# A two-layer decoder trunk: the stages after the recurrence joined into one pipeline over tiles

**Profiler page.** One profiled execution on the slowest core, in us unless ns is written; L12 is line 12 of the kernel. 1 busy time (PEld: TensorE's weight loads), 2 busy tenths in 40 slices (PEclk: granted clock), 3 DMA queues, 4 the chain that ended last, 5 costly groups with the idle time before them and its releaser, 6 DMA issues.

```text
span 2833.0 us, 42239 instructions; the slowest of 8 cores (2812.7 to 2833.0 us)
## 1 busy us (share of the span) xinstructions
PE 1865.0 (66%) x13260; PEld 1022.4 (36%) x13260; DVE 1166.6 (41%) x2097; ACT 944.0 (33%) x1956; POOL 866.6 (31%) x1743
## 2 busy tenths in 40 slices
PE   0266666666566666666666566642958888888778
PEld 0134334344344334334344343431423333333333
DVE  0245455455555545545554554530233333333312
ACT  1433444444444444344443443430242111111111
POOL 4023333333333233243333333330312232222213
PEclk9977787787877787788787887755978999999889
DMA  3300000000000000000000000007011112211141
GB/s 72 105 16 16 16 16 1 16 1 1 1 1 1 16 16 1 1 1 16 16 1 1 1 1 1 1 1 185 1 23 23 30 32 37 37 31 30 23 92 80
DMA packets 32759, 68.14 MB, mean 24 GB/s; under 512 B 7200, under 2 KB 7456, under 8 KB 32544
## 3 DMA queue, kind: packets, MB, share of 16 engines
q0 software_dynamic: 20496, 37.82, 8.0%
q1 hardware_dynamic: 12048, 27.62, 3.0%
HBM read 94.86 MB, written 8.39 MB: 36 GB/s over the span
## 4 chain that ended last, share of the span: by engine, by line
PE 50%; DVE 11%; issue 10%; POOL 10%; ACT 9%; DMA 6%; another core or an unknown queue 2%; DVEq 1%; POOLq 1%; ACTq 0%; SPq 0%
PE psum L218 47%; DVE cacc L799 4%; POOL kd L1196 3%; POOL bv L1191 3%; PE psum L219 2%; DMA sc_w<-w_sc 2%; ACT ktv L534 2%; DVE U L799 2%; DMA hT<-gdn_w_out 2%; ACT cacc L534 1%; DVE St L799 1%; DMA AQ<-x 1%; ACT L534 1%; POOL rk L1147 1%
## 5 line engine op out<-in xcount | busy, mean ns | idle before, releaser
L218 PE MATMUL psum<-hT,sc_w 128*128 128x512 bf16 x2048 | 475.6, 397 | 65.3 <-DMA sc_w<-w_sc 63.9
L218 PE MATMUL psum<-hT,yT 128*128 128x512 bf16 x1536 | 394.5, 419 | 88.7 <-DMA hT<-gdn_w_out 53.1
L799 DVE SCALAR_TENSOR_TENSOR cacc<-psum,gcw,cacc 128x512 f32<-128x512 f32 x384 | 287.7, 750 | 238.1 <-ACT cacc L534 210.3
L218 PEld LDWEIGHTS psum<-hT,sc_w 128*128 128x128 bf16 x2048 | 206.8, 101 | 333.9 <-issue 113.9
L218 PE MATMUL psum<-X,AQ 128*128 128x64 bf16 x1536 | 93.9, 214 | 350.6 <-POOL X L1181 181.1
L800 DVE TENSOR_TENSOR Mb<-psum,mask 128x512 bf16<-128x512 f32 x192 | 132.6, 691 | 351.8 <-PE psum L218 351.8
L218 PEld LDWEIGHTS psum<-hT,yT 128*128 128x128 bf16 x1536 | 158.4, 106 | 293.8 <-issue 150.5
L218 PEld LDWEIGHTS psum<-X,AQ 128*128 128x128 bf16 x1536 | 75.0, 111 | 401.0 <-issue 397.1
L534 ACT ACTIVATE cacc<-psum,gcw 128x512 f32<-128x512 f32 x128 | 87.9, 687 | 351.8 <-PE psum L218 351.8
L800 DVE TENSOR_TENSOR sc_cu<-psum,scrA 128x512 f32<-128x512 f32 x64 | 44.3, 692 | 292.7 <-PE psum L218 292.7
L218 PE MATMUL psum<-hT,gw 128*128 128x512 bf16 x512 | 162.8, 475 | 0.0
(11 more groups left out here) (156 smaller groups left out, 3459.0 us busy)
## 6 DMA issues: line engine op xcount, KB each, us to landing
sc_w<-w_sc POOLq DMA_DIRECT2D x64, 256.0 KB, 5.6
AQ<-x SPq DMA_DIRECT2D x16, 512.0 KB, 3.6
xs<-x SPq DMA_DIRECT2D x16, 512.0 KB, 25.8
out<-xs SPq DMA_DIRECT2D x16, 512.0 KB, 2.7
yT<-w_gdn POOLq DMA_DIRECT2D x16, 256.0 KB, 7.4
gw<-w_gdn POOLq DMA_DIRECT2D x16, 256.0 KB, 5.4
hT<-gdn_w_out POOLq DMA_DIRECT2D x4, 1024.0 KB, 38.2
hT<-sc_w_out POOLq DMA_DIRECT2D x4, 1024.0 KB, 19.0
```

The lines of the kernel that those rows point to most:

```text
L218: mm = lambda out, l, r, start=True, stop=True: e.matmul(out, lhsT=l, rhs=r, start=start, stop=stop)
L799: stt = lambda o, a, s, b, op0, op1: e.scalar_tensor_tensor(out=o, in0=a, scalar=s, in1=b, op0=op0, op1=op1)
```

**Old kernel.**

| what | us |
|---|---|
| median of 3 runs (2834.69 to 2838.31) | 2837.59 |
| the profiled execution: span of the slowest core (fastest core 2812.7) | 2833.0 |
| busy: TensorE | 1865.0 |
| busy: VectorE, ScalarE, GpSimd | 1166.6, 944.0, 866.6 |

**Task.**

```python
D_MODEL, BATCH, SEQ, DEPTH, NORM_EPS = 1024, 8, 2048, 2, 1e-6

def gated_deltanet_mixer(h, w_in, conv_w, a_log, dt_bias, norm_w, w_out):
    ...                       # recurrence over chunks; o: (BATCH, SEQ, 2048)
    return o.reshape(bsz, t, GDN_V).astype(h.dtype) @ w_out          # (2048, 1024)

def short_conv_mixer(h, w_in, conv_w, w_out):
    u, b_gate, c_gate, z = jnp.split(h @ w_in, 4, axis=-1)           # (1024, 8192)
    y = b_gate * causal_depthwise_conv(c_gate * u, conv_w)           # width 3
    return (y * jax.nn.silu(z)) @ w_out                              # (2048, 1024)

def reference(x, pre_norm_w, post_norm_w, gdn_w_in, ...):
    for i in range(DEPTH):
        h = rms_norm(x, pre_norm_w[i]).astype(x.dtype)
        if i % 2 == 0:
            y = gated_deltanet_mixer(h, ...)
        else:
            y = short_conv_mixer(h, ...)
        x = x + rms_norm(y, post_norm_w[i]).astype(x.dtype)
    return x
```

**Change tried.** The output weight of the DeltaNet layer is loaded during steps 29 and 31 of the recurrence, half of it into columns of `hT` that no later step reads, half into `gw`, the buffer of the projection weights. The barriers after the recurrence's own are gone. The first output projection, the post-norm, the residual, the pre-norm of layer 1 and its transposes run as one pipeline over the 16 tiles; the transposed tiles go into `yT`, whose columns of that tile have been read. The convolution has two whole sets of weights and writes its result to `hT` and the upper half of `yT`. The second output weight has a buffer of its own and is loaded during the first four groups of channels. The residual is held in four tiles; each tile is stored to DRAM (`mid`) and read again for the second layer.

```diff
@@ -60,8 +52,8 @@

         sb = maker(st)
         hT = sb("hT", [128, 8, T], BF16)
-        wout = hT[:].rearrange("p a b -> p (a b)").rearrange("p (j c) -> p j c", c=D)
         yT = sb("yT", [128, 16, T], BF16)
...
@@ -149,18 +140,25 @@

         tst = ExitStack()
         tb = maker(tst)
-        xs = tb("xs", [128, NT, D])
+        xs = [tb(f"xs{i}", [128, D]) for i in range(4)]
+        wout1 = tb("wout1", [128, 16, D], BF16)
+        scwa = tb("scwa", [128, 4, 8, 128], BF16)
         scrA, scrB = tb("scrA", [128, D]), tb("scrB", [128, D])
         tmps = (scrA, scrB)
-        ssq, sdq, rsq = [[tb(f"{n}{l}", [128, NT]) for l in range(2)] for n in ("ssq", "sdq", "rsq")]
+        ssq, sdq, rsq = [[tb(f"{n}{l}", [128, NT]) for l in range(3)] for n in ("ssq", "sdq", "rsq")]
         ccw = tb("sc_cw", [128, 3, 16])
-        scw = [tb(f"sc_w{i}", [128, 8, 128], BF16) for i in range(5)]
         cu = tb("sc_cu", [128, 2 + T])
         ct1 = [tb(f"sc_t1{i}", [128, 512]) for i in range(2)]
         cgg = [tb(f"sc_g{i}", [128, 512]) for i in range(2)]
-        wn = tb("wn", [128, D])
-        junk = tb("junk", [128, D], BF16)
-        hn = [tb(f"hn{i}", [128, D], BF16) for i in range(2)]
+        wn = [tb(f"wn{i}", [128, D]) for i in range(2)]
+        hn = [cgg[i][:].bitcast(BF16) for i in range(2)]
+        junk = ct1[0][:].bitcast(BF16)
+        wout0 = lambda j: hT[:, j, 0:D] if j < 8 else gw[:, j - 8].rearrange("p a b -> p (a b)")
+        h2 = yT[:, 0:8, :]
+        y2 = lambda j: hT[:, j, :] if j < 8 else yT[:, j, :]
+        scw = lambda j, ty: scwa[:, ty] if j % 2 == 0 else gw[:, ty]
+        pT2 = [pbank(b).bitcast(BF16) for b in (4, 5)]
+        sbk = ((0, 1, 6, 7), (2, 3, 4, 5))
         tst.close()
...
@@ -495,51 +493,78 @@
                     ktr(n, 1)
             phase_end(e, 2)

-            def out_proj(l):
-                for t in range(NT):
-                    b0 = (t % 2) * 2
+            def out_proj(l, t):
+                b0 = (t % 2) * 2
+                if l == 0 and t >= 2:
+                    e.wait_ge(S("pp_free"), t - 1)
+                if l == 1:
+                    e.wait_ge(S("sc_y"), 61 + t // 4)
                     if t >= 2:
-                        e.wait_ge(S("pp_free"), 16 * l + t - 1)
-                    for half in range(2):
-                        for j in range(16):
-                            if t == 0 and half == 0 and j % 4 == 0:
-                                e.wait_ge(S(f"wo{j // 4}"), 16 * (l + 1))
-                            i = mm(pbank(b0 + half), yT[:, j, t * 128:(t + 1) * 128],
-                                   wout[:, j, half * 512:(half + 1) * 512], j == 0, j == 15)
-                    i.then_inc(S("op_done"), 1)
-
-            out_proj(0)
-            phase_end(e, 3)
-            norm_transposes(1)
-            phase_end(e, 4)
+                        e.wait_ge(S("pp_free"), 16 + t - 1)
+                    else:
+                        e.wait_ge(S("sc_free_a"), 63 + t)
+                        e.wait_ge(S("sc_free_d"), 63 + t)
+                for half in range(2):
+                    for j in range(16):
+                        if t == 0 and half == 0 and j % 4 == 0:
+                            e.wait_ge(S(f"wo{j // 4}"), 16 * (l + 1))
+                        lhs = yT[:, j, t * 128:(t + 1) * 128] if l == 0 else y2(j)[:, t * 128:(t + 1) * 128]
+                        w = wout0(j) if l == 0 else wout1[:, j, :]
+                        i = mm(pbank(b0 + half), lhs, w[:, half * 512:(half + 1) * 512], j == 0, j == 15)
+                i.then_inc(S("op_done"), 1)
+
+            def h2_transposes(t):
+                e.wait_ge(S("hn_ready"), 16 + t + 1)
+                if t >= 2:
+                    e.wait_ge(S("ht_copied"), 16 + t - 1)
+                for dc in range(8):
+                    i = tr(pT2[t % 2][:, dc * 128:(dc + 1) * 128], hn[t % 2][:, dc * 128:(dc + 1) * 128])
+                i.then_inc(S("tn_done"), 1)
+
+            def sc_unit(j, nb):
+                q = 4 * j + nb
+                if q >= 2:
+                    e.wait_ge(S("sc_free_a"), q - 1)
+                    e.wait_ge(S("sc_free_d"), q - 1)
+                if j == 0:
+                    e.wait_ge(S("ht_copied"), 16 + 4 * nb + 4)
+                if q == 0:
+                    e.wait_ge(S("pp_free"), 15)
+                if q == 1:
+                    e.wait_ge(S("pp_free"), 16)
+                    e.wait_ge(S("ht_copied"), 32)
+                for ty in range(4):
+                    if nb == 0:
+                        e.wait_ge(S(f"scw{4 * (j % 2) + ty}"), 16 * (j // 2 + 1))
+                    for kc in range(8):
+                        i = mm(pbank(sbk[q % 2][ty]), scw(j, ty)[:, kc, :], h2[:, kc, nb * 512:(nb + 1) * 512],
+                               kc == 0, kc == 7)
+                    i.then_inc(S("sc_done"), 1)
+
+            for t in range(NT):
+                out_proj(0, t)
+                if t >= 2:
+                    h2_transposes(t - 2)
             for j in range(16):
                 for nb in range(4):
-                    q = 4 * j + nb
...
-            phase_end(e, 5)
-            out_proj(1)
+                    sc_unit(j, nb)
+                    if j == 0 and nb == 0:
+                        h2_transposes(14)
+                        h2_transposes(15)
+            for t in range(NT):
+                out_proj(1, t)
...

...
-            out_stats(0)
-            phase_end(e, 3)
-            norm(1)
-            phase_end(e, 4)
+            def out_stats(l, t):
+                b0 = (t % 2) * 2
+                pp = psum[:, b0:b0 + 2, :].rearrange("p a b -> p (a b)")
+                x = 2 * t if l == 0 else 32 + t
+                e.wait_ge(S("op_done"), 16 * l + t + 1)
+                if x:
+                    e.wait_ge(S("osum"), x)
+                act(junk, pp, AF.Square, accum_out=ssq[l][:, t:t + 1]).then_inc(S("osum"), 1)
+                e.wait_ge(S("osum"), x + 1)
+                act(sdq[l][:, t:t + 1], ssq[l][:, t:t + 1], AF.Sqrt, scale=1.0 / D, bias=EPS).then_inc(S("osd"), 1)
+
+            def mid_stats(t):
+                e.wait_ge(S("xadd"), t + 1)
+                e.wait_ge(S("osum"), 2 * t + 1)
+                act(junk, xs[t % 4][:], AF.Square, accum_out=ssq[2][:, t:t + 1]).then_inc(S("osum"), 1)
+                e.wait_ge(S("osum"), 2 * t + 2)
+                act(sdq[2][:, t:t + 1], ssq[2][:, t:t + 1], AF.Sqrt, scale=1.0 / D, bias=EPS).then_inc(S("msd"), 1)
+
+            def h2_copy(t):
+                e.wait_ge(S("tn_done"), 16 + t + 1)
+                i = e.copy(out=h2[:, :, t * 128:(t + 1) * 128], in_=pT2[t % 2].rearrange("p (a b) -> p a b", b=128))
+                i.then_inc(S("ht_copied"), 1)
...
+
+            for t in range(NT):
+                out_stats(0, t)
+                mid_stats(t)
+                if t >= 2:
+                    h2_copy(t - 2)
+            h2_copy(14)
...
+                    sc_evict(j, nb)
+            e.wait_ge(S("sc_y"), 64)
+            for t in range(NT):
+                out_stats(1, t)
...

-            def out_scale(l):
...
-
-            out_scale(0)
-            phase_end(e, 3)
-            norm(1)
...
+            def out_scale(l, t):
+                b0 = (t % 2) * 2
+                pp = psum[:, b0:b0 + 2, :].rearrange("p a b -> p (a b)")
+                e.wait_ge(S("osd"), 16 * l + t + 1)
+                e.reciprocal(out=rsq[l][:, t:t + 1], in_=sdq[l][:, t:t + 1]).then_inc(S("ors"), 1)
+                e.wait_ge(S("ors"), 16 * l + t + 1)
+                if t >= 2:
+                    e.wait_ge(S("xadd"), 16 * l + t - 1)
+                stt(tmps[t % 2][:], pp, rsq[l][:, t:t + 1], wn[0][:], ALU.mult, ALU.mult).then_inc(S("pp_free"), 1)
+
+            def mid_norm(t):
+                e.wait_ge(S("msd"), t + 1)
+                e.reciprocal(out=rsq[2][:, t:t + 1], in_=sdq[2][:, t:t + 1]).then_inc(S("mrs"), 1)
+                e.wait_ge(S("mrs"), t + 1)
+                if t >= 2:
+                    e.wait_ge(S("tn_done"), 16 + t - 1)
+                stt(hn[t % 2], xs[t % 4][:], rsq[2][:, t:t + 1], wn[1][:], ALU.mult, ALU.mult).then_inc(S("hn_ready"), 1)
+
+            e.wait_ge(S("wpost0"), 16)
+            e.wait_ge(S("wpre1"), 16)
+            out_scale(0, 0)
+            for t in range(1, NT):
+                out_scale(0, t)
+                mid_norm(t - 1)
+            mid_norm(NT - 1)
...
+                if n == 29:
+                    e.wait_ge(S("z_mm"), 56)
+                    e.wait_ge(S("c_mm"), 112)
+                    for h in range(2):
+                        e.dma_start(out=hT[:, 4 * h:4 * h + 4, 0:D], in_=gows[:, 4 * h:4 * h + 4, :]).then_inc(
+                            S(f"wo{h}"), 16)
+                if n == 31:
+                    e.wait_ge(S("c_mm"), 128)
+                    for h in range(2):
+                        e.dma_start(out=gw[:, 4 * h:4 * h + 4].rearrange("p j a b -> p j (a b)"),
```

(152 more changed lines are left out.)

14 lines of the change are left out of this document (removed).

**After the run.** Run time went down by 7.3%.

The changed kernel takes 2629.14 us (median of 4 runs, 2625.39 to 2633.22) against 2836.14 us for the kernel before in the same comparison: a ratio of 0.9271, with a 95% interval of 0.9244 to 0.9297, or 207 us less. The forecast was 2624 us. In some runs on this chip the cores of one die run at a lower clock; all times here are of runs without that.

The account below looks back on a forecast made before the run. ScalarE's loop was to bound the first output projection and matmuls the convolution; 142 + 10 + 441 + 110 + 9 - 5 = 707 us of tail for 921, 214 less than 2833.0, hence about 2624 us, range 2600 to 2660.

Parts of the forecast that it names:

- The convolution: Convolution stage of the tail: without gaps bound by matmuls, 64 units of 6.9 us, 441 us (538 before).
- The full clock over 650 us of matmuls: Tail: if the full clock isn't granted, half of it throughout gives 1320 us, kernel about 3250 us; slower 0.02.
- The first pipeline: First output projection: ScalarE's loop, about 8.7 us a tile against TensorE's 7.6, sets the stage, some 142 us.
- a cold first tile: Start of the first output projection's pipeline: about 12 us for the first tile, before 15 x 8.7.
- The join between the first pipeline and the convolution: Convolution's second unit needs the last tile normalised, leaving TensorE idle for some 10 us.
- the overlap of the loop's last tile with the first unit: Between first output projection and convolution: last tile runs beside the first unit, taking off some 5 us.
- The first weight load: Start of the tail: loading the first output weight late again was expected to add 42 to 52 us.
- The sum: Whole tail: 142 + 10 + 441 + 110 + 9 - 5 = 707 us for 921, 214 us less.
- The end after the last matmul: After the second output projection: 9 us, as before.
- What was called free: Row traffic to DRAM has tens of microseconds of slack; early weight load costs the recurrence at most a few microseconds.

**Why the prediction was right, and which of its terms were off.**

**The cause.** The change keeps TensorE supplied with weights after the recurrence ("the tail"). The kernel is 207 us faster (2629 for 2836 us) because TensorE no longer waits for weights in the tail, and so doesn't run at the lower clock after such waits either. Put back one at a time in the changed kernel, the pieces cost: five buffers for the convolution weights instead of two whole sets 97.7 us; the second output weight loaded when it is wanted 32.9 us; the first one loaded after the recurrence 28.0 us, and 17.7 us more with the traffic of twelve further tiles of x beside it. Each was put back alone, so their sum is an approximation; it is 176 of the 209 us by which the tail of a core got shorter (920.0 to 710.8 us). The other 33 us are the difference, or 41 if the convolution is counted by the 90 us that it got shorter and not by the 98 that it cost to put back. They fit the norm stage, 57 us by itself before, which now runs inside the first projection, and the barriers. No run undid those alone, so their share is argued and not shown.

**The convolution (538 to 441 us was said).** It took 448.1 us. Of the 7 us more, 4.9 are the pause between its first two units, which the prediction counted apart, and 1.4 are the second unit, which took 8.35 us behind that pause and not 6.9. Right in its mechanism: TensorE waited 63.9 us for weights before and 33 us more were put down to the clock behind the waits. With five buffers in the changed kernel, 68.0 us of waits came back and about 30 us beside them, and the clock fell from 1.00 to between 0.91 and 0.95.

**The full clock over 650 us of matmuls, the strongest way to a slower kernel.** The prediction feared half the clock throughout, for a tail of 1320 us and a kernel of 3250 (1912 us ahead of the tail and 1320 make 3232). The full clock was granted: the windows of the convolution and of the second projection show 1.00. 464 weight loads, each with its matmul of 512 columns, start in 100 us of the convolution, one per 0.2155 us. The Trainium skill ("TensorE: Matmul & The Clock Gate", Wait — 56ns, not 53.3ns?) gives 215.7 ns from one such matmul to the next at the full clock, and the trace agrees.

**The first pipeline (142 us, a loop of 8.7 us on ScalarE against 7.6 us on TensorE).** The limit was named rightly and both sizes were off, in opposite directions. The loop's period is 8.08 us. The prediction added ScalarE's operations up end to end, and they overlap at their ends: the squares of 1.26 us hold the loop for 1.13 and 1.16 us, the second root of 0.20 for 0.04, the copy of 1.0 for 0.88. That is 0.5 of the 0.6 us, and the rest is in the hops between engines. Moving the copy of 1.0 us out of the loop, into ScalarE's wait for GpSimd, took 9.8 us off the tail, and TensorE was then busy for 59.90 of 60 us, 7.35 us a tile. The start was put too low: "a cold first tile" of 12 us, and what followed it, left out that VectorE needs the pre-norm weights before its first scaling. They came behind four tiles of x and beside the convolution weights, 14.8 us after their issue, and VectorE started at 1934.9 us though the root had been there at 1928.5. That delay of 6.4 us was never made up, since the loop behind it has no slack: with those weights ahead of the tiles of x, and the convolution weights after the fourth residual add, the tail was 5.8 us shorter. Nor do the 12 us have room for the rest of the first tile's way: 11.4 us went to its matmuls, square and root, and 5.4 more from its scaling to its second root. That the stage came out at 143.8 us for 142, from its first matmul (1917.1) to the last tile's second root (2060.9), is luck: 15 rounds took 120.4 us and not 130.5, the first tile 23.4 us and not 12.

**The join between the first pipeline and the convolution (10 us idle, less 5 for the overlap of the loop's last tile with the first unit).** The pause was put at twice its size and came out at 4.9 us: the first unit of the convolution ran from 2053.0 to about 2059.9 us, and the second began at 2064.8, when the last normalised tile had been transposed and copied. The overlap is there: the loop's last tile ended at 2060.9 us.

**The first weight load (57 us taken away).** The prediction built the new tail from its parts and didn't have to divide the 57 us from the issue of this load to unbroken matmuls; I took all of them for the load's own when I expected 42 to 52 us from loading the weight late again, and that was wrong: the tail grew by 28.0 us only. The load itself then takes 37 us, with four tiles of x beside it and not 16, and about 9 us of these, by difference, are hidden: 6.4 since the norm weights hold up the first scaling anyway, the others are not accounted for. With twelve tiles of x added beside the late load, 17.7 of the 20 us came back. So a part of the 57 us was not the weight's own but came from the tiles of x, of which the changed kernel loads four at first. The Trainium skill ("DMA: Bandwidth & Descriptors", Issuing engines are not separate DMA queues) says that transfers from SyncE's and from GpSimd's queue run on the same 16 DMA engines and interleave; this run agrees, as loads on SyncE's queue moved the landing of GpSimd's from 32.0 to 47.2 us.

**The sum.** 707 us were forecast from the first weight's old place to the end, and 706.4 us were measured from the first matmul of the tail (1917.1) to the end (2623.5): 584.0 to the end of the convolution for 588, 110.7 for 110, 11.7 for 9. So close a sum is in part luck, as the misses above cancel. The end after the last matmul is 2.9 us longer than before (11.7 for 8.8). Nearly all of it lies after the last store: on the eight cores the profile's last instruction ends 3.3 to 3.4 us after the store's last packet, and in the kernel before it is 0.6 to 0.7 us. Just as the store ends, each core of the changed kernel fetches one packet of 8 KB on the queue for instructions, and none of the kernel before does; that this fetch is the cause is not shown. The total was missed by 5 us: the end of the recurrence alone scatters between 1886 and 1926 us over the cores of all these profiles, and the slowest core is the one that counts.

**What was called free cost nothing that shows.** The stores of the residual and their reloads never appear as a wait of GpSimd or ScalarE in the first pipeline, and the recurrence ends within the same scatter with the early load (medians of 1896.9 to 1912.5 us in five kernels) and with the late one (1907.9 and 1903.8).

**What to carry to other kernels.**

Where a saturated engine waits for a weight at each group, count the wait and the clock behind it: here 68 us of waits cost 98. A load that is taken off the critical path is worth what it costs in the new surroundings, not in the old; see which other traffic and which other waits share its time. When stages are joined into one in-order pipeline, write down the round trip through each engine's program: work that doesn't belong to the round trip goes where the engine waits anyway, and whatever the first tile needs is loaded first.

**What the runs showed of the hardware.**

VectorE's pre-norm (both inputs in SBUF, 128x1024) takes 1.29 us alone, and 3.39 us when it starts just after GpSimd's add of the same size: 3.38 to 3.46 us in all 120 such cases on the eight cores, and never in the others. The timeline of the changed kernel (start, length, what):

```profile
1998.92 1.28 DVE L844 SCALAR_TENSOR_TENSOR scrA<-psum,rsq,wn 128x1024 f32<-128x1024 f32 x1 [0.17 <-DVE rsq L1039]
...
2000.41 2.35 POOL L1371 TENSOR_TENSOR xs<-xs,scrA 128x1024 f32<-128x1024 f32 x1 [5.73 <-DVE scrA L844]
2000.45 3.40 DVE L844 SCALAR_TENSOR_TENSOR sc_g<-xs,rsq,wn 128x1024 bf16<-128x1024 f32 x1 [0.17 <-DVE rsq L1047]
```

GpSimd's add ends at 2002.76 us and VectorE's operation 1.09 us later, at 2003.85, so it does most of its own 1.29 us after the add and did nearly nothing beside it, while GpSimd's add keeps its 2.35 us. The scaling with one input in PSUM takes 1282 to 1285 ns, but it never runs beside an add, so it is no test of this. The Trainium skill ("SBUF — State Buffer", Who interferes with whom) says that a VectorE instruction with two SBUF inputs contends with a GpSimd instruction that reads SBUF, and that the later one blocks; the trace agrees. It cost nothing here, as VectorE's pre-norm isn't on ScalarE's loop and GpSimd's add, which is, keeps its time; it would cost where the pre-norm itself set the pace.
